# Decoder trunk: prompt attention's probabilities turned on VectorE in blocks of 32, and its value products issued on 32-row tiles

## The chip, the cores and the metric

One core of one Trainium2 chip runs the whole program. The metric is the device time of that core in microseconds (us), the median of three runs. The engines are named as in the profile: PE is TensorE, DVE is VectorE, ACT is ScalarE, POOL is GpSimd, SP is SyncE, which issues most transfers.

## The reference, cut to what matters

Two layers (DEPTH = 2) over 288 tokens: a prompt of 256 and 32 sample tokens (8 sequences of 4). In each layer an input projection feeds four mixers, whose outputs are gated, projected and added, and a feed-forward block follows. The change is inside mixer D, sliding-window attention over the prompt, with 8 query heads, 2 key/value heads (kvh) of width 64 and a window of 128:

```
mask = (d >= 0) & (d < WINDOW) & (kpos >= 0)          # d = query position - key position
p = exp(s - m);  denom = sum(p) + exp(sink - m)
o = einsum('...hgqs,...shd->...qhgd', p / denom, v)
```

Queries 0 to 127 (block 0) see keys 0 to 127; queries 128 to 255 (block 1) see keys 0 to 255; in both only a band of keys is not masked. The change also moves one product of mixer A (gated linear attention), the decay `a_lr @ w_alpha2`, two products per layer whose result goes through bias, abs, exp and log.

## The kernel before, in words

Activations lie with features on partitions and tokens along the free axis, so a product with a weight block gives 128 features x 288 tokens. A weight block is 128 x 1024 in fp32. SP loads it into `raw` (RING = 4 slots), ACT rounds it to `w_hi` (L916), POOL or DVE forms the rest `w_lo` (L1771, L1282), and PE makes three products per 128 rows (L442, L443, L447): 24 for one block, called a tile here. A tile's sum lies in PSUM bank 0 or 1, by turns, until ACT drains it (`drain_z` L921, `drain_gate` L927). PE can begin tile t only when tile t - 2 is drained (`bank_wait`).

A layer begins with 34 tiles of the input projection (0 to 33) and 32 gate tiles (34 to 65). The mixers' small work is threaded between tiles. Each engine has a generator `mixers`, and `yield from at("name")` holds it until the engine has come to the place `STEP["name"]`. On PE place t means that tile t has been issued. On ACT place t means that tile t - 1 has been drained and block t + 3 rounded: ACT's drain of tile 34 comes after all that ACT has to do at place 34. A step whose number lies below that of the step in front of it follows it at once. On each engine everything runs in program order, and a wait holds what is behind it. DVE takes its mixer steps in order too, with pieces of the depthwise convolution (L1365, 31 taps in two halves) between them by `CONV_RUNS`.

Around the change, in both layers, before:
- PE after tile 35, all in one burst: the sample probabilities turned (L539, L541), block 0's probabilities turned (L546, 8 transposes), block 1's (L555, 16, of which the second 8 wait until ACT has copied block 0's out of banks 2 and 3), sample values (L564, L570), prompt values (L579 and L583, six products of 512 columns into banks 4 and 5), the decay product (L591, banks 2 and 3), and the tokens of mixer A's values turned (L457, L602).
- ACT at place 34: the last exponentials of block 1, the copies of the turned sample probabilities (L1014, L1015), then of the prompt ones (L1019, L1021, L1023, 128 x 1024 each). At place 36: `smp_od` (L1026), `prompt_od` (L1033, L1034), half of the convolution's output (`conv_out`, L954 and L957, which waits for DVE's first half), then the decay (L1041 bias, L1044 to L1046).
- DVE: after each exponential it scales the probabilities (`softmax_out`, L1414), then goes on with the convolution; the first half of it must be done for ACT's L957.
- SP: nothing for attention in this stretch, only weight loads (L342).

```
                pe.wait_ge(E("probs1_copied"), l1)
                pe.wait_ge(E("tok_copied"), l1)
                ...
                for a in range(2):
                    for kvh in range(2):
                        r = slice(64 * kvh, 64 * kvh + 64)
                        mm = pe.matmul(ps[r, 5, :], vt[:, a, r], prob1_t[:, a, 512 * kvh:512 * kvh + 512],
```

Of the kernel before, what the change touches and what calls it, by code (L numbers as in the profile page):

```python
# [23 lines left out]
DEPTH, D_MODEL, SEQ, DEC_B, DEC_T, PAST = 2, 1024, 256, 8, 4, 2048  # L24
# [3 lines left out]
P = 128  # L28
TS = DEC_B * DEC_T
T = SEQ + TS  # L30
KC = D_MODEL // P
# [56 lines left out]
for _name, _n in (("eps6", 1), ("eps5", 1), ("heads", TS), ("of_head", P), ("ident", P), ("upper", P), ("band", 2 * P),  # L88
# [12 lines left out]
    exp0=20, exp1=25, probs_turned=21, probs_copied=31, prompt_pv=26, prompt_od=25, smp_scores=27, conv0=35,  # L101
    conv1=48, exp_s=33, probs_s_turned=35, probs_s_copied=32, smp_pv=26, smp_od=36, decay_in=24, decay_log=22,
# [4 lines left out]
    in1=66, in2=66, in3=73, v_turn=3, k_turn=42, probs1_turned=0)  # L107
# [32 lines left out]
def trunk_program(nc, dram):  # L140
# [3 lines left out]
    with ctx:  # L144
# [71 lines left out]
        prob0_t = prob_t[:, 0:1024]  # L216
        prob1_t = prob_t[:, 1024:3072].rearrange("p (a n) -> p a n", a=2)
# [115 lines left out]
        def _(sp):  # L333
            def row(name, i):
                return dram[name][i:i + 1].rearrange("a p n -> (a p) n")

            def load(src, g, units):

                slot = g % RING
                if g >= RING:  # L340
                    wait_lo(sp, g - RING)
                sp.dma_start(raw[:, slot, 0:units * UNIT], src).then_inc(raw_in[slot], 16)  # L342
# [35 lines left out]
            for l in range(DEPTH):  # L378
                g0 = l * BLOCKS
                for b in range(NZ):  # L380
                    if g0 + b > 1:
                        load(row("w_z", l * NZ + b), g0 + b, 8)
                    if l == 0 and b in (4, 7, 10, 14, 18):
                        small_loads(0, (4, 7, 10, 14, 18).index(b))
                    if b in (24, 30):

                        old, new = ("cache_k", "k_sample") if b == 24 else ("cache_v", "v_sample")
                        sp.dma_start(dram[new][l:l + 1].rearrange("a b t n -> (a b) t n")[:, 0:WIN - DEC_T, :],
                                     dram[old][l:l + 1].rearrange("a b t n -> (a b) t n")[:, DEC_T:WIN, :])\
# [45 lines left out]
        def _(pe):  # L435
# [33 lines left out]
            def mixers(l, l1):  # L469
# [73 lines left out]
                yield from at("probs_turned")  # L543
                pe.wait_ge(E("probs0"), l1)
                for h in range(8):
                    mm = pe.transpose(ps[:, 2 + h // 4, (h % 4) * P:(h % 4 + 1) * P], prob0[:, h, :], c("ident"))  # L546
                mm.then_inc(E("probs0_turned"), 1)
                yield from at("probs1_turned")
                pe.wait_ge(E("probs1"), l1)
                for a in range(2):  # L550
                    if a:
                        pe.wait_ge(E("probs0_copied"), l1)
                    for h in range(8):
                        kvh, j = h // 2 % 2, 2 * (h // 4) + h % 2
                        mm = pe.transpose(ps[:, 4 - 2 * a + kvh, j * P:(j + 1) * P],  # L555
                                          prob1[:, h, a * P:(a + 1) * P], c("ident"))
                    mm.then_inc(E("probs1_turned"), 1)
# [17 lines left out]
                pe.wait_ge(E("probs1_copied"), l1)  # L575
                pe.wait_ge(E("tok_copied"), l1)
                for kvh in range(2):
                    r = slice(64 * kvh, 64 * kvh + 64)
                    pe.matmul(ps[r, 4, :], vt[:, 0, r], prob0_t[:, 512 * kvh:512 * kvh + 512], start=True, stop=True)  # L579
                for a in range(2):  # L580
                    for kvh in range(2):
                        r = slice(64 * kvh, 64 * kvh + 64)
                        mm = pe.matmul(ps[r, 5, :], vt[:, a, r], prob1_t[:, a, 512 * kvh:512 * kvh + 512],  # L583
                                       start=a == 0, stop=a == 1)
                mm.then_inc(E("prompt_pv"), 1)
                yield from at("decay_in")

                pe.wait_ge(E("lr_ready"), l1)
                pe.wait_ge(small_in, l1 * 48)
                for k in range(2):  # L590
                    mm = pe.matmul(ps[:, 2 + k, 0:T], w_a2[:, k * P:(k + 1) * P], lr[:, :], start=True, stop=True)  # L591
                mm.then_inc(E("decay_in"), 1)
# [306 lines left out]
        def _(act):  # L899
# [60 lines left out]
            def mixers(l, l1):  # L960
# [34 lines left out]
                for blk, src, sums in ((0, prob0, "exp0"), (1, prob1, "exp1")):  # L995
# [21 lines left out]
                yield from at("probs_copied")  # L1017
# [15 lines left out]
                act.activation(z[:, D_Q:D_Q + 4, 0:P], ps[:, 4, :].rearrange("p (j q) -> p j q", j=4), ACT.Copy)  # L1033
                act.activation(z[:, D_Q:D_Q + 4, P:SEQ], ps[:, 5, :].rearrange("p (j q) -> p j q", j=4), ACT.Copy)\  # L1034
                    .then_inc(E("prompt_od"), 1)
# [3 lines left out]
                act.wait_ge(E("decay_in"), l1)  # L1039
                for k in range(2):  # L1040
                    ins = act.activation(e_last[:, k, :], ps[:, 2 + k, 0:T], ACT.Identity, bias=p("b_alpha", k))  # L1041
                ins.then_inc(E("decay_y"), 1)
                act.wait_ge(E("decay_y"), l1)
                link(act.activation(e_pos, e_last, ACT.Abs), l)  # L1044
# [221 lines left out]
        def _(dve):  # L1266
# [150 lines left out]
            def mixers(l, l1, conv_steps):  # L1417
# [42 lines left out]
                softmax_out(l, l1, slice(0, 8), prob0, "probs0")  # L1460
                yield
# [4 lines left out]
                softmax_out(l, l1, slice(8, 16), prob1, "probs1")  # L1466
                yield
# [5 lines left out]
                link(dve.tensor_scalar(bcum, e_last, 0.0, None, ALU.min), l)  # L1473
# [474 lines left out]
```

## Time and profile before

| | |
|---|---|
| median of 3 runs | 1085.18 us (1085.07 to 1085.5) |
| span of the profiled execution | 1083.3 us, first to last instruction |
| time that lies around the span | 1.9 us (1085.18 less 1083.3) |
| PE busy | 1077.8 us, 99% |
| DVE / ACT / POOL busy | 704.7 / 592.6 / 452.5 us |
| TensorE clock granted | 1.000 over the span |
| packets, bytes moved | 62492, 181.46 MB |

The page gives no time of the profiled execution beside its span; the runs' median stands for it. An engine's busy time is an average over stages with different limits; the chain that ended last tells which engine the end waited for. In the chain, one fp32 product shows as two records, a transpose as one.

### The profile page before, as it was taken

Reading aid. Unit: us, or ns where it says so; the run is one execution under the profiler, and the core shown is the slowest. Engines: PE = TensorE matmul, PEld = TensorE weight load, DVE = VectorE, ACT = ScalarE, POOL = GpSimd, SP = SyncE. Lnnn points to the kernel's source line nnn. Section 1 sums busy time; section 2 is a strip of 40 time slices with the busy share of each in tenths; the row PEclk is TensorE's granted clock in tenths of the full one; section 3 lists DMA queues with packets and bytes.
Section 4 is the critical chain, followed back from the end, with each engine's and each line's share of the span. In section 5 each row is a group of like instructions: output and inputs, shape, how many; then the busy total and the mean of one; then the engine's idle time right before and its main releaser. Section 6 shows DMA issues by size and latency. Waiting matters only on the chain.

```text
span 1083.3 us, 20521 instructions
## 1 busy us (share of the span) xinstructions
PE 1077.8 (99%) x8563; PEld 1054.7 (97%) x8563; DVE 704.7 (65%) x1019; ACT 592.6 (55%) x900; POOL 452.5 (42%) x251
## 2 busy tenths in 40 slices
PE   9999999999999999999999999999999999999999
PEld 8999989999999999999999998999999999999998
DVE  7698689565875555555549756795567765555543
ACT  6655674778455444444446456657765464444431
POOL 2777655673732111101177866656737221111000
PEclk9999999999999999999999999999999999999999
DMA  8755444454555765555544545534454655455552
GB/s 266 280 174 164 148 141 133 122 153 155 175 171 191 209 204 190 170 164 171 178 152 155 168 154 152 155 118 139 154 156 155 213 174 175 157 169 163 178 170 85
DMA packets 62492, 181.46 MB, mean 168 GB/s; under 512 B 16544, under 2 KB 19232, under 8 KB 61728
## 3 DMA queue, kind: packets, MB, share of 16 engines
q1 hardware_dynamic: 61392, 176.07, 52.8%
q10 hardware_dynamic: 1008, 4.08, 1.0%
q8 instruction: 68, 1.11, 0.4%
q14 instruction: 24, 0.20, 0.1%
HBM read 174.90 MB, written 7.27 MB: 168 GB/s over the span
## 4 chain that ended last, share of the span: by engine, by line
PE 98%; DMA 1%; ACT 0%; POOL 0%; DVE 0%; SPq 0%; issue 0%; POOLq 0%
PE ps L442 31%; PE ps L447 30%; PE ps L443 30%; DMA x<-in_x 1%; PE ps L462 0%; PE ps L640 0%; PE ps L533 0%; PE ps L758 0%; PE ps L583 0%; PE ps L457 0%; PE ps L661 0%; PE ps L652 0%; PE ps L591 0%; PE ps L499 0%; PE ps L729 0%; PE ps L485 0%
## 5 line engine op out<-in xcount | busy, mean ns | idle before, releaser
L442 PE MATMUL ps<-x_hi,w_hi 128*128 128x288 f32 x1952 | 582.9, 299 | 1.4 <-DVE x_lo L1297 0.5
L443 PE MATMUL ps<-x_lo,w_hi 128*128 128x288 f32 x1952 | 575.8, 295 | 0.0
L447 PE MATMUL ps<-x_hi,w_lo 128*128 128x288 f32 x1952 | 574.0, 294 | 0.0
L916 ACT ACTIVATE w_hi<-raw 128x1024 fp32r<-128x1024 f32 x314 | 325.8, 1051 | 143.9 <-PE ps L447 128.5
L1771 POOL TENSOR_TENSOR w_lo<-raw,w_hi 128x1024 fp32r<-128x1024 f32 x129 | 332.3, 2588 | 161.7 <-ACT w_hi L916 161.1
L442 PEld LDWEIGHTS ps<-x_hi,w_hi 128*128 128x128 f32 x1952 | 365.8, 187 | 9.2 <-issue 6.2
L447 PEld LDWEIGHTS ps<-x_hi,w_lo 128*128 128x128 f32 x1952 | 367.5, 188 | 0.0
L443 PEld LDWEIGHTS ps<-x_lo,w_hi 128*128 128x128 f32 x1952 | 366.5, 188 | 0.4
L1282 DVE TENSOR_TENSOR w_lo<-raw,w_hi 128x1024 fp32r<-128x1024 f32 x185 | 232.1, 1256 | 119.0 <-ACT w_hi L916 119.0
L1795 POOL TENSOR_TENSOR work<-work,rs 128x288 f32<-128x288 f32 x44 | 35.8, 814 | 237.8 <-ACT work L1243 237.8
L447 PE MATMUL ps<-h_hi,w_lo 128*128 128x288 f32 x352 | 104.4, 296 | 0.0
L442 PE MATMUL ps<-h_hi,w_hi 128*128 128x288 f32 x352 | 104.0, 296 | 0.0
L443 PE MATMUL ps<-h_lo,w_hi 128*128 128x288 f32 x352 | 102.6, 292 | 0.0
L1365 DVE SCALAR_TENSOR_TENSOR ps<-hist_p,prm,ps 128x256 f32<-128x256 f32 x240 | 96.7, 481 | 0.3
L1243 ACT ACTIVATE work<-work 128x288 f32<-128x288 f32 x44 | 19.6, 445 | 107.8 <-DVE work L1726 107.8
L1790 POOL TENSOR_TENSOR zg<-zg 128x288 f32<-128x288 f32 x48 | 53.1, 1130 | 48.6 <-DVE zg L1686 48.5
L921 ACT ACTIVATE zg<-ps,prm 128x288 f32<-128x288 f32 x52 | 25.9, 499 | 79.9 <-PE ps L447 79.9
L1756 POOL TENSOR_TENSOR work<-work 128x288 f32<-128x288 f32 x21 | 25.7, 1225 | 100.2 <-ACT work L1150 100.2
L443 PEld LDWEIGHTS ps<-h_lo,w_hi 128*128 128x128 f32 x352 | 67.1, 191 | 0.0
L442 PEld LDWEIGHTS ps<-h_hi,w_hi 128*128 128x128 f32 x352 | 66.1, 188 | 0.0
L447 PEld LDWEIGHTS ps<-h_hi,w_lo 128*128 128x128 f32 x352 | 66.0, 187 | 0.0
L927 ACT ACTIVATE zg<-ps,prm 128x288 f32<-128x288 f32 x64 | 31.7, 496 | 56.9 <-PE ps L447 56.7
(258 smaller groups left out, 1053.9 us busy)
## 6 DMA issues: line engine op xcount, KB each, us to landing
raw<-in_w_up SPq DMA_DIRECT2D x88, 512.0 KB, 4.0
raw<-in_w_z SPq DMA_DIRECT2D x66, 512.0 KB, 3.7
raw<-in_w_gate SPq DMA_DIRECT2D x64, 512.0 KB, 3.5
raw<-in_w_branch SPq DMA_DIRECT2D x32, 512.0 KB, 3.5
raw<-in_w_down SPq DMA_DIRECT2D x32, 512.0 KB, 3.6
raw<-in_w_out SPq DMA_DIRECT2D x16, 512.0 KB, 3.5
raw<-in_w_down SPq DMA_DIRECT2D x16, 384.0 KB, 3.3
kv<-in_state ACTq DMA_DIRECT2D x2, 1024.0 KB, 4.8
```

The costliest lines, as they stand in the source:

```text
L442: pe.matmul(out, wh, rh, start=start, stop=False)
L443: pe.matmul(out, wh, rl, start=False, stop=False)
L447: return pe.matmul(out, w_lo[:, slot, u * UNIT:(u + 1) * UNIT], rh, start=False, stop=stop)
L916: act.activation(w_hi[:, slot, :], raw[:, slot, :], ACT.Copy).then_inc(hi_done, 1)
L921: ins = act.activation(z[:, t, :], ps[:, t % 2, 0:T], ACT.Identity, bias=p("b_in", t))
L927: act.activation(gate[:, t, :], ps[:, t % 2, 0:T], ACT.Identity, bias=p("b_gate", t)).then_inc(bank_free[t % 2], 1)
L1282: dve.tensor_tensor(w_lo[:, slot, :], raw[:, slot, :], w_hi[:, slot, :].bitcast(f32), ALU.subtract)\
L1365: ins = dve.scalar_tensor_tensor(out=acc, in0=src, scalar=w, in1=acc, op0=ALU.mult, op1=ALU.add)
L1756: pool.tensor_tensor(sq[:, 0, :], sq[:, 0, :], sq[:, k, :], ALU.add).then_inc(squares, 1)
L1771: pool.tensor_tensor(w_lo[:, slot, :], raw[:, slot, :], w_hi[:, slot, :].bitcast(f32), ALU.subtract).then_inc(lo_pool, 1)
L1790: pool.tensor_tensor(gate[:, d, :], gate[:, d, :], gate[:, t, :], ALU.add).then_inc(summed, 1)
L1795: pool.tensor_tensor(gate_s[:, k % 2, :], gate_s[:, k % 2, :], rs[:, :], ALU.mult).then_inc(gate_ready, 1)
```

## The change

Block 0's and block 1's probabilities are turned by two DVE instructions, which transpose each 32 x 32 block in place: keys then lie on partitions only within a group of 32, and a head's 128 queries are spread over the four row groups. So the values are laid out to match (`v_rows`, by 16 small transfers on SP's queue per layer, 32 partitions each), and every product takes 32 rows (queries' group q), 64 columns of values and 128 moving columns (4 heads x 32 queries), writing bank 2 + q. Only key groups inside the band are used: 30 (q, key group) pairs, two kvh each. The transposes on PE and ACT's three copies go; the decay product and its bias move ahead, between tile 35 and tile 36; sample and prompt values come after tile 36, and mixer A's values are turned after tile 37. `decay_y` and `v_rows` lie in gate tiles not yet in use.

```
-    exp0=20, exp1=25, probs_turned=21, probs_copied=31, prompt_pv=26, prompt_od=25, ...
-    conv1=48, exp_s=33, probs_s_turned=35, probs_s_copied=32, smp_pv=26, smp_od=36, decay_in=24, decay_log=22,
+    conv1=48, exp_s=33, probs_s_turned=35, probs_s_copied=32, smp_pv=36, smp_od=36, decay_in=24, decay_log=22,
-    in1=66, in2=66, in3=73, v_turn=3, k_turn=42, probs1_turned=0)
+    in1=66, in2=66, in3=73, v_turn=37, k_turn=42)
 # SP
+                def value_rows(q):
+                    for j in range(4):
+                        sp.dma_start(v_rows[TS * q:TS * q + TS].rearrange("p (a j) n -> p a j n", j=4)[:, :, j, :],
+                                     vt[TS * j:TS * j + TS, :, :]).then_inc(E("v_rows_in"), 16)
                 for b in range(4 * KC):
                     load(row("w_gate", l * 4 * KC + b), g0 + G0 + b, 8)
+                    if b == 0:
+                        sp.wait_ge(E("tok_copied"), l + 1)
+                    if b < 2:
+                        value_rows(2 * b)
+                        value_rows(2 * b + 1)
 # PE, after tile 35: 24 transposes go, the decay product comes here; after tile 36:
+                pe.wait_ge(E("probs0_turned"), l1)
+                pe.wait_ge(E("probs1_turned"), l1)
+                pe.wait_ge(E("decay_y"), l1)
+                pe.wait_ge(E("v_rows_in"), l1 * 256)
+                for turn in range(9):
+                    for q in range(4):
+                        keys = [(0, k) for k in range(q + 1)] + [(1, k) for k in range(q, q + 5)]
+                        if turn >= len(keys):
+                            continue
+                        rows = slice(TS * q, TS * q + TS)
+                        blk, k = keys[turn]
+                        for kvh in range(2):
+                            r = slice(64 * kvh, 64 * kvh + 64)
...
+                            mm = pe.matmul(out, v_rows[rows, k, r], probs, start=k == (q if blk else 0),
+                                           stop=k == (q + 4 if blk else q))
 # ACT, place 34
-                act.wait_ge(E("probs0_turned"), l1)
-                act.activation(prob0_t, ps[:, 2:4, :], ACT.Copy).then_inc(E("probs0_copied"), 1)
-                act.wait_ge(E("probs1_turned"), 2 * l + 1)
-                act.activation(prob1_t[:, 0, :], ps[:, 4:6, :], ACT.Copy)
-                act.wait_ge(E("probs1_turned"), 2 * l + 2)
-                act.activation(prob1_t[:, 1, :], ps[:, 2:4, :], ACT.Copy).then_inc(E("probs1_copied"), 1)
+                act.wait_ge(E("decay_in"), l1)
+                for k in range(2):
+                    ins = act.activation(decay_y[:, k, :], ps[:, 2 + k, 0:T], ACT.Identity, bias=p("b_alpha", k))
+                ins.then_inc(E("decay_y"), 1)
 # DVE
                 softmax_out(l, l1, slice(0, 8), prob0, "probs0")
+                dve.wait_ge(E("probs0"), l1)
+                dve.transpose(prob0_t, prob0).then_inc(E("probs0_turned"), 1)
...
                 softmax_out(l, l1, slice(8, 16), prob1, "probs1")
+                dve.wait_ge(E("probs1"), l1)
+                dve.transpose(prob1_t, prob1).then_inc(E("probs1_turned"), 1)
```

## Rows read from the trace of the kernel before

**Rows 1.** The page: busy time by engine, and the chain's share by engine.
```profile
PE 1077.8 (99%) x8563; PEld 1054.7 (97%) x8563; DVE 704.7 (65%) x1019; ACT 592.6 (55%) x900; POOL 452.5 (42%) x251
...
PE 98%; DMA 1%; ACT 0%; POOL 0%; DVE 0%; SPq 0%; issue 0%; POOLq 0%
```

**Rows 2.** Windows: the four tiles before layer 0's burst; busy per engine, clock, DMA share.
```profile
119.90:132.90 13.00, 13.00 (x100) 13.00 (x99) 6.88 (x14) 9.19 (x28) 9.47 (x5) 1.00 0.54 164
```

**Rows 3.** Chain in order of time, layer 0's burst: start us, us, what.
```profile
133.05 0.22 PE ps L539 x2
...
133.49 0.89 PE ps L546 x8
...
134.40 1.03 ACT work L1019
...
135.48 1.09 PE ps L555 x8
136.57 0.36 PE ps L564 x4
...
137.98 0.90 PE ps L579 x4
138.88 1.72 PE ps L583 x8
140.59 1.17 PE ps L591 x4
141.76 1.01 PE ps L457 x32
...
143.80 0.14 PE ps L442
```

**Rows 4.** Chain in order of time, 32 products of 32*64 32x128, and a tile's first record.
```profile
226.10 1.14 PE ps L729 x63
227.24 0.33 PE ps L442
```

**Rows 5.** Timeline of ACT: start us, us, what, idle before it and what ended it.
```profile
133.80 0.36 ACT L1015 ACTIVATE zg<-ps 32x256 f32<-32x256 f32 x1
...
140.64 0.60 ACT L1033 ACTIVATE zg<-ps 128x512 f32<-128x512 f32 x1 [0.17 <-PE ps L583]
...
142.11 0.96 ACT L954 ACTIVATE zg<-zg,prm 128x32 f32<-128x32 f32 x4 [0.38 <-DVE ps L1365]
...
143.69 0.89 ACT L1041 ACTIVATE work<-ps,prm 128x288 f32<-128x288 f32 x2
...
146.04 0.69 ACT L1046 ACTIVATE work<-work 128x576 f32<-128x576 f32 x1
147.03 0.50 ACT L927 ACTIVATE zg<-ps,prm 128x288 f32<-128x288 f32 x1 [0.30 <-PE ps L447]
```

**Rows 6.** Timeline of DVE: layer 0's probabilities and convolution, then layer 1's convolution.
```profile
125.88 1.56 DVE L1411 TENSOR_TENSOR small<-small 128x2 f32<-128x2 f32 x1 [7.82 <-ACT small L1002]
...
131.94 2.29 DVE L1414 TENSOR_TENSOR work<-work,small 128x2048 f32<-128x2048 f32 x1
134.15 7.92 DVE L1365 SCALAR_TENSOR_TENSOR ps<-hist_p,prm,ps 128x256 f32<-128x256 f32 x20
...
160.09 1.86 DVE L1492 SCALAR_TENSOR_TENSOR qz<-zg,work 64x576 f32<-64x576 f32 x2 [2.97 <-ACT work L1053]
...
670.11 6.36 DVE L1365 SCALAR_TENSOR_TENSOR ps<-hist_p,prm,ps 128x256 f32<-128x256 f32 x16
```

**Rows 7.** Timeline of DVE: a permutation within groups of 32 partitions, and a two-operand pass.
```profile
80.66 1.81 DVE L1428 STREAM_SHUFFLE work<-zg 128x1440 f32<-128x1440 f32 x1
...
86.03 3.75 DVE L1430 TENSOR_TENSOR zg<-zg,cst 128x1440 f32<-128x1440 f32 x1
```

**Rows 8.** SP: its loads of gate blocks (ns of one, first and last start), and L388.
```profile
L342 SPq DMA_DIRECT2D raw<-in_w_gate x13: 327/328/328, 106.3 to 157.4; - x13
...
72.31 0.80 SPq L388 DMA_DIRECT2D out_k_sample<-in_cache_k  x1
```

More of the change, by code:

```diff
@@ L100 @@
     lr_sums=8, c_gate=8, qk_sq=14, qk_sums=14, qk_rstd=3, qk_turned=15, scores0=25, tok_copied=27, scores1=9,
-    exp0=20, exp1=25, probs_turned=21, probs_copied=31, prompt_pv=26, prompt_od=25, smp_scores=27, conv0=35,
-    conv1=48, exp_s=33, probs_s_turned=35, probs_s_copied=32, smp_pv=26, smp_od=36, decay_in=24, decay_log=22,
+    exp0=20, exp1=25, prompt_pv=26, prompt_od=25, smp_scores=27, conv0=35,
+    conv1=48, exp_s=33, probs_s_turned=35, probs_s_copied=32, smp_pv=36, smp_od=36, decay_in=24, decay_log=22,
     v_copied=40, decay_exp=35, att_in=41, k_copied=43, gelu=46, chunks=43, smp_old=33, old_out=44, smp_out=47,
@@ L215, in trunk_program @@
         prob1 = prob[:, 1024:3072].rearrange("p (h k) -> p h k", k=2 * P)
-        prob0_t = prob_t[:, 0:1024]
-        prob1_t = prob_t[:, 1024:3072].rearrange("p (a n) -> p a n", a=2)
+        prob0_t = prob_t[:, 0:1024].rearrange("p (h k) -> p h k", k=P)
+        prob1_t = prob_t[:, 1024:3072].rearrange("p (h k) -> p h k", k=2 * P)
+        v_rows = zg[:, NZ + 4 * KC - 4:NZ + 4 * KC, :].rearrange("p a t -> p (a t)")[:, 0:1024]\
+            .rearrange("p (c n) -> p c n", n=P)
+        decay_y = zg[:, NZ + 3 * KC:NZ + 3 * KC + 2, :]
         c_free = zg[:, C_G:C_G + 4, :].rearrange("p a t -> p (a t)")
@@ L542, in mixers @@
                 mm.then_inc(E("probs_s_turned"), 1)
[L543 to L557, printed above, removed]
+                yield from at("decay_in")
+                pe.wait_ge(E("shift1"), l1)
+                pe.wait_ge(E("lr_ready"), l1)
+                pe.wait_ge(small_in, l1 * 48)
+                for k in range(2):
+                    mm = pe.matmul(ps[:, 2 + k, 0:T], w_a2[:, k * P:(k + 1) * P], lr[:, :], start=True, stop=True)
+                mm.then_inc(E("decay_in"), 1)
                 yield from at("smp_pv")
@@ L574, in mixers @@
                 yield from at("prompt_pv")
[L575 to L584, printed above, removed]
@@ L585, in mixers @@
-                mm.then_inc(E("prompt_pv"), 1)
[L586 to L592, printed above, removed]
+                pe.wait_ge(E("probs0_turned"), l1)
+                pe.wait_ge(E("probs1_turned"), l1)
+                pe.wait_ge(E("decay_y"), l1)
@@ new lines, in mixers @@
+                pe.wait_ge(E("v_rows_in"), l1 * 256)
+                heads0 = prob0_t.rearrange("p (v j) k -> p v j k", v=2)
+                heads1 = prob1_t.rearrange("p (i v u) k -> p v i u k", v=2, u=2)
+                for turn in range(9):
[7 more added lines that the diff above has]
+                            r = slice(64 * kvh, 64 * kvh + 64)
+                            if blk:
+                                probs = heads1[rows, kvh, :, :, TS * k:TS * k + TS]
+                                out = ps[r, 2 + q, P:2 * P].rearrange("p (i u n) -> p i u n", i=2, u=2)
+                            else:
+                                probs = heads0[rows, kvh, :, TS * k:TS * k + TS]
+                                out = ps[r, 2 + q, 0:P].rearrange("p (j n) -> p j n", j=4)
+                            mm = pe.matmul(out, v_rows[rows, k, r], probs, start=k == (q if blk else 0),
+                                           stop=k == (q + 4 if blk else q))
@@ L1016, in mixers @@
                     .then_inc(E("probs_s_copied"), 1)
-                yield from at("probs_copied")
-                act.wait_ge(E("probs0_turned"), l1)
-                act.activation(prob0_t, ps[:, 2:4, :], ACT.Copy).then_inc(E("probs0_copied"), 1)
-                act.wait_ge(E("probs1_turned"), 2 * l + 1)
-                act.activation(prob1_t[:, 0, :], ps[:, 4:6, :], ACT.Copy)
-                act.wait_ge(E("probs1_turned"), 2 * l + 2)
-                act.activation(prob1_t[:, 1, :], ps[:, 2:4, :], ACT.Copy).then_inc(E("probs1_copied"), 1)
+                act.wait_ge(E("decay_in"), l1)
+                for k in range(2):
+                    ins = act.activation(decay_y[:, k, :], ps[:, 2 + k, 0:T], ACT.Identity, bias=p("b_alpha", k))
+                ins.then_inc(E("decay_y"), 1)
                 yield from at("smp_od")
@@ L1032, in mixers @@
                 act.wait_ge(E("prompt_pv"), l1)
-                act.activation(z[:, D_Q:D_Q + 4, 0:P], ps[:, 4, :].rearrange("p (j q) -> p j q", j=4), ACT.Copy)
-                act.activation(z[:, D_Q:D_Q + 4, P:SEQ], ps[:, 5, :].rearrange("p (j q) -> p j q", j=4), ACT.Copy)\
-                    .then_inc(E("prompt_od"), 1)
+                for blk in range(2):
+                    ins = act.activation(
+                        z[:, D_Q:D_Q + 4, blk * P:(blk + 1) * P].rearrange("p j (q n) -> p q j n", q=4),
+                        ps[:, 2:6, blk * P:(blk + 1) * P].rearrange("p q (j n) -> p q j n", j=4), ACT.Copy)
+                ins.then_inc(E("prompt_od"), 1)
                 yield from at("conv0")
@@ L1038, in mixers @@
                 yield from at("decay_log")
[L1039 to L1042, printed above, removed]
                 act.wait_ge(E("decay_y"), l1)
-                link(act.activation(e_pos, e_last, ACT.Abs), l)
+                link(act.activation(e_pos, decay_y, ACT.Abs), l)
                 link(act.activation(e_pos, e_pos, ACT.Exp, scale=-1.0), l)
@@ L1472, in mixers @@
                 dve.wait_ge(E("decay_y"), l1)
-                link(dve.tensor_scalar(bcum, e_last, 0.0, None, ALU.min), l)
+                link(dve.tensor_scalar(bcum, decay_y, 0.0, None, ALU.min), l)
                 dve.wait_ge(E("decay_log"), l1)
```

## The prediction

> **What bounds the kernel now.** I read first the page's busy times and the shares of its chain [rows 1]: PE is busy 99% of the span and holds 98% of the chain, so the kernel is as long as what PE is given to do plus the little it waits. DVE, ACT and POOL are busy 65, 55 and 42%, so work moved to them is free only where they have an idle stretch ahead of the moment PE needs them. Next a window of plain tiles [rows 2]: 13.00 us hold about 100 products, 0.133 us each, and 24 of them make a tile of 3.2 us; the granted clock is 1.00, which is 2.4 GHz. Then the chain in order of time through layer 0's burst after tile 35 [rows 3]: the reader sees 10.75 us (133.05 to 143.80), all PE but one piece of ACT. Layer 1's burst repeats it 535.96 us later (the convolution piece that follows the scaling starts at 134.15 and 670.11) [rows 6]. Last the timelines of ACT and DVE around it [rows 5, 6], because once the burst is cut, tiles 36 to 38 need banks that only ACT frees.
>
> **What goes from PE.** L546, the wait for ACT's first copy, and the half of L555 behind it: 133.49 to 136.57, 3.08 us. The six value products of 512 columns: 137.98 to 140.59, 2.61 us [rows 3]. That is 5.69 us a layer. ACT loses three copies, the first of which shows as 1.03 us [rows 3].
>
> **What comes to PE.** 30 pairs x 2 kvh = 60 products, two records each as all fp32 products here: 120 records of form 32*64 32x128. The trace has this form, with the row group and then the column half turning over innermost and one bank per row group, as in the new loop: 32 products, 63 records seen of 64, in 1.14 us, 17.8 ns a record [rows 4]. 120 x 17.8 = 2.1 us. In the last three turns only three, two and one row groups are left, so less overlaps: 24 of the records; at 27 ns each for those, 0.2 us more. I take 2.3 us. Bounds: below 2.1. Above, the same form without a change of row group (L564, 4 records in 0.36 us, 90 ns each) gives 10.8 us; I stay with L729, which is the same form in the same order. Other strides in the moving operand cost nothing I can show.
> Each burst also costs an entry: a tile's first record takes 0.33 us after L729 [rows 4], where one inside a tile takes 0.14 [rows 3], so 0.2. There are now three bursts for one: 0.4 us.
> PE alone would gain 5.69 - 2.3 - 0.4 = 3.0 us a layer.
>
> The Trainium skill (TensorE: Matmul & The Clock Gate, section "Wait — 56ns, not 53.3ns?") speaks against my price: a matmul's start-to-start never drops below about 25 ns however small it is. L729's records come at 17.8 ns, so on this form the trace does not agree. An estimate from the page's floor is 120 x 25 = 3.0 us for the products instead of 2.1 to 2.3.
>
> **Where ACT takes part of it back: tile 36.** Tile 36 needs bank 0, which ACT frees by draining tile 34, and ACT does that only after all of its place 34. Before, the burst of 10.75 us hid this. Now PE has 0.44 us of sample transposes and the decay product, 1.17 us (L591) [rows 3], and wants tile 36 at 133.49 + 1.17 = 134.66. ACT can only then begin the bias it now has at place 34 (two of L1041, 0.89 us), and then the drain (0.50 us, of which 0.1 overlaps) [rows 5]: 134.70 + 0.89 + 0.40 = 136.0. PE stands 1.35 us, idle that the kernel before does not have. Tile 36, with an entry of 0.2, ends at 136.04 + 3.4 = 139.4. Sample values take 136.57 to 137.98, 1.41 us [rows 3]: 140.85. The new products: 143.15.
>
> **Tile 38.** PE goes on: entry 0.2, tile 37 3.2, then L457 and L602 (141.76 to 143.80, 2.04 us) [rows 3]: tile 38 is wanted at 148.6. It needs ACT's drain of tile 36, behind all of place 36: the two output copies (140.64 to about 141.7, 1.1 us, with L954 in layer 0 held 0.38 more), then from L954's start at 142.11 to L1046's end at 146.73, 4.62 us, less L1041's 0.91 which moved: 3.71 us [rows 5]. After the products end at 143.15: copies to 144.3, plus 3.71 = 148.0, drain (0.4 more) 148.4. PE comes at 148.6, so in layer 1 ACT is just in time.
>
> **DVE's two transposes.** The trace has none. The nearest row is the shuffle within 32 partitions, single operand, fp32: 1440 elements in 1.81 us; plain passes of DVE take (2.29 us for 2048) about the same per element [rows 6, 7]. For 2048 I take 2.45 us, for 1024 1.4 us. Bounds: below nothing, above the slow two-operand pass, 1440 elements in 3.75 us, scaled 5.3 us [rows 7]. Block 0's lies in DVE's idle 7.82 us before the sample probabilities [rows 6]: free. Without that cover 1.4 us would go into what follows. Block 1's starts at 134.25, right behind its scaling; PE needs it at 140.85, DVE has it at 136.7: free for the products, up to 6.5 us of length. But behind it in DVE's order stands the first half of the convolution, for which ACT's L954 waits. In layer 0 it ended at 134.15 + 7.92 = 142.07 and now ends at 144.5, later than the 144.3 at which ACT is ready: L954 begins at 144.55, tile 38's bank is free at 148.7, and with the 0.2 of restart it stands as if begun at 148.9. In layer 1 the piece is 6.36 us [rows 6], 1.56 shorter, and ends in time.
> The Trainium skill (Vector Engine (DVE) Microarchitecture Reference, "3.8 The reshape front-end and per-opcode configuration") lets the 32 x 32 transpose run at one element per cycle per lane; an estimate with the 0.96 GHz of VectorE: DVE Perf Modes, Specifications, is 2.13 us for 2048 elements and 0.3 us less delay in layer 0. No trace here shows a transpose.
>
> **The sum.** Before, tile 38 began at 143.80 + 6.4 = 150.2. Layer 0: 150.2 - 148.9 = 1.3 us. Layer 1: 150.2 - 148.6 = 1.6 us. Together 2.9 us; the span 1083.3 becomes 1080.4, and with the 1.9 us around it 1082.3. That is 1085.18 - 2.9, 0.27%.
>
> **Behind it.** DVE's path to the attention factors of mixer A starts about 2.4 us later (L957's end) and is due 1.3 us earlier; the idle there is 2.97 us [rows 6], so at worst 0.8 us a layer come through. I expect its other waits to swallow that and cost it at nothing, but keep 1.6 us for the range.
> **SP.** It waits for `tok_copied`, behind which stands only the load of block 35, and issues 16 transfers a layer in two groups. An issue is 0.33 us for a plain load and 0.80 for a three-dimensional one [rows 8]: 2.6 to 6.4 us a group, against 3.2 us a tile. Block 34's load is issued at 106.3; ACT rounds that block three tiles ahead of PE, at about 117 (133.05 less two tiles is tile 34, less three more). With some 4 us to land that leaves about 7 us of cover for either group, so nothing. The rows of values are needed only at 140.85. If the groups ran together at the upper price, 12.8 us, block 36 could come some 3 us late: once per layer.
>
> **Rivals.**
> - Wider spacing: the products with changing strides go at L457's 31.6 ns a record (32 in 1.01 us; 141.76 on [rows 3]) instead of 17.8. The products take 3.8 us, 1.5 more; both layers are then led by PE, gain 0.1 each: 1085.0. The mechanism is a fixed price per record, whatever runs beside it. For it: the last turns have little to overlap. Against it: L729. At 25 ns (3.0 us) tile 38 moves by 0.7 us to 149.3, a gain of 0.9 a layer: 1083.4; the skill's floor, cited above, is this case.
> - Slower: the row groups don't overlap, since products accumulate over several passes, which L729 doesn't. At 90 ns, 10.8 us, 8.5 more: each layer loses 8.5 - 1.6 = 6.9 us, 1099.0. It decides from 32 ns a record (3.9 us) on, and is past 0.2% from 42 ns.
> - The transpose at 5.3 us: layer 0's convolution ends at 147.4, tile 38 stands as if begun at 151.7, 1.5 us lost; layer 1's at 145.8, and nothing gained: 1086.7. For it: other DVE passes doubled. Against: the shuffle did not.
> - ACT never holds PE, because it frees banks earlier than I read: 3.0 us x 2 gained, 1079.2. Against it: program order at place 34.
> - DVE late behind, or a weight load late: 1083 to 1085.
>
> **Numbers.** Chances: forecast 0.56, with its own range 1080.8 to 1083.7; wider spacing 0.14; transpose long 0.09; no hold by ACT 0.06; no overlap 0.06; late behind 0.09. What a measurement here tells from no change is 0.2%, 2.2 us, so faster means below 1083.0. Four fifths of the forecast's own range lie there, 0.45, with the ACT case 0.51, and some of the spacing case (25 ns and less) and of the late cases bring 0.58. Slower: no overlap 0.06 and the upper ends of the transpose and late cases, 0.11. Same 0.31. The range leaves out the ACT case and the case of no overlap: 1080.2 to 1086.7.
>
> **What would show it.** PE waits about 1.35 us for ACT's drain at tile 36 in both layers; for tile 38 only layer 0 waits, 0.1 to 0.3 us, with L954 released by DVE; the 120 records take 2.1 to 2.5 us; the long transpose takes 2.3 to 2.6 us; the stretch from the first sample transpose to tile 38's beginning shrinks from 17.15 us to about 15.8 and 15.6. I am wrong if the records stand above 30 ns, the transposes above 4 us, if PE waits anywhere after tile 38 where it didn't, or if the granted clock falls below 1.00 at the new gap; each tile at 1.2 GHz would cost 3.2 us more.

## The result and the profile after

| | before | after |
|---|---|---|
| median, same chip | 1085.12 us (4 runs, 1084.98 to 1085.5) | 1101.47 us (4 runs, 1100.05 to 1102.09) |
| ratio | 1 | 1.0148, 95% interval 1.0136 to 1.016 |
| span of the profiled execution | 1083.3 us | 1099.4 us |
| mean granted clock | 1.000 | 0.992 |

The forecast was 1082.3 us with a range up to 1086.7. The kernel became 16 us slower. The first lines to read are the page's, against [rows 1]: busy time by engine, and the chain's share by engine.

```profile
PE 1075.4 (98%) x8731; PEld 1056.2 (96%) x8731; DVE 724.1 (66%) x1023; ACT 586.4 (53%) x894; POOL 454.9 (41%) x251
...
PE 91%; DVE 6%; ACT 1%; DMA 1%; issue 0%; POOL 0%; SPq 0%; ACTq 0%; POOLq 0%
```

PE has less to do than before, yet DVE, which held nothing of the chain, now holds 6% of it. Where it holds PE is in the waits of PE: who waited for whom, us in total, times, longest.

```profile
PE ps L628 <- DVE work L1507: 15.6, 2, 8.2
PE ps L456 <- ACT zg L940: 3.2, 3, 1.5
```

L628 is mixer A's attention factors (L615 before), L1507 is the decayed key `k_neg` that they need (L1495 before). One wait in each layer makes 15.6 us, four tiles behind tile 38, the last that the change was seen to touch. Up to there the kernel does what was forecast. PE's timeline in layer 0 (start us, us, what, idle before and what ended it), against [rows 3] and [rows 4]:

```profile
136.02 0.37 PE L456 MATMUL ps<-x_hi,w_hi 128*128 128x288 f32 x1 [1.47 <-ACT zg L940]
...
140.78 2.31 PE L603 MATMUL ps<-work,zg 32*64 32x128 f32 x120
...
148.74 0.37 PE L456 MATMUL ps<-x_hi,w_hi 128*128 128x288 f32 x1 [0.23 <-ACT zg L940]
...
169.96 1.13 PE L628 MATMUL ps<-qz,work 64*64 64x64 f32 x32 [8.20 <-DVE work L1507]
```

Tile 38 begins at 148.74, forecast 148.9, some 1.3 us ahead of the kernel before (150.03 in the same view). In layer 1 the stretch from the first sample transpose to tile 38 takes 15.3 us, forecast 15.6. The 120 small records take 2.3 us. Then PE runs to 161.76 (169.96 less 8.20), 1.16 us ahead of the start of L615 before (162.92), and stands.

What DVE does in that time is the line of its timeline to compare. First the kernel before (the two exclusive scans, a copy, four differences, a piece of the convolution, `qz`, `k_neg`):

```profile
147.62 1.41 DVE L1478 TENSOR_TENSOR_SCAN work<-cst,work 128x288 f32<-128x288 f32 x2
149.06 2.49 DVE L1480 COPY work<-work 128x576 f32<-128x576 f32 x1
151.59 0.42 DVE L1484 TENSOR_TENSOR work<-work 128x256 f32<-128x256 f32 x1
151.93 2.39 DVE L1486 TENSOR_TENSOR work<-work 128x32 f32<-128x32 f32 x1
...
161.96 0.76 DVE L1495 TENSOR_TENSOR work<-zg,work 128x576 f32<-128x576 f32 x1
```

and the same work after, with the piece of the convolution that comes ahead of it:

```profile
146.24 0.87 DVE L1375 TENSOR_SCALAR ps<-hist_p,prm 128x256 f32<-128x256 f32 x2 [1.75 <-ACT zg L970]
...
149.87 5.66 DVE L1490 TENSOR_TENSOR_SCAN work<-cst,work 128x288 f32<-128x288 f32 x2
155.56 2.49 DVE L1492 COPY work<-work 128x576 f32<-128x576 f32 x1
158.09 2.52 DVE L1496 TENSOR_TENSOR work<-work 128x256 f32<-128x256 f32 x1
...
163.42 5.63 DVE L1504 SCALAR_TENSOR_TENSOR qz<-zg,work 64x576 f32<-64x576 f32 x2
169.06 0.76 DVE L1507 TENSOR_TENSOR work<-zg,work 128x576 f32<-128x576 f32 x1
```

The same two scans take 1.41 us and 5.66 us. `qz` takes 1.86 [rows 6] and 5.63. A difference of 32 columns took 2.39 us already in the kernel before, one of 256 columns 0.42 beside it: a duration that has nothing to do with the size. What the long ones have in common is seen in POOL's timeline, before and after, where it forms `w_lo`:

```profile
148.56 2.68 POOL L1771 TENSOR_TENSOR w_lo<-raw,w_hi 128x1024 fp32r<-128x1024 f32 x1 [4.80 <-ACT w_hi L916]
151.76 2.52 POOL L1771 TENSOR_TENSOR w_lo<-raw,w_hi 128x1024 fp32r<-128x1024 f32 x1 [0.52 <-ACT w_hi L916]
```

and after:

```profile
149.62 10.70 POOL L1783 TENSOR_TENSOR w_lo<-raw,w_hi 128x1024 fp32r<-128x1024 f32 x4 [8.01 <-ACT w_hi L929]
163.27 5.16 POOL L1783 TENSOR_TENSOR w_lo<-raw,w_hi 128x1024 fp32r<-128x1024 f32 x2 [2.96 <-ACT w_hi L929]
```

So far this is a reading: DVE's long passes fall where POOL works, and each is longer by a bit less than one pass of POOL (2.4 us), whatever its own size. The first experiment tests it. Before, POOL's passes come one by one, a tile (3.2 us) apart; after, four follow each other, and the scans start 0.25 us behind the first of them. ACT brings that about (start us, us, what):

```profile
146.10 0.68 ACT L1052 ACTIVATE work<-zg 128x576 f32<-128x576 f32 x1
...
148.50 1.05 ACT L929 ACTIVATE w_hi<-raw 128x1024 fp32r<-128x1024 f32 x1
...
149.83 1.06 ACT L929 ACTIVATE w_hi<-raw 128x1024 fp32r<-128x1024 f32 x1
```

It sits through place 36 (the output copies, L970, the logarithm L1052 to L1054) and rounds two blocks in a row behind it. DVE waits for L970 in the same place, 1.75 us, and then has 3.6 us of work ahead of the scans. So ACT sets both POOL and DVE going, and they meet. In the kernel before, the scans began 0.94 us ahead of POOL's pass (147.62 and 148.56).

The sum for layer 0, by these rows: DVE's scans start 2.25 us later (149.87 against 147.62), last 4.25 us more, `qz` lasts 3.77 more, the pieces between 0.2 less (the copy keeps its turn, a difference has one in either kernel), and the idle of 2.97 us before `qz` [rows 6] is used up: 2.25 + 4.25 + 3.77 - 0.2 - 2.97 = 7.1 us. `k_neg` starts 169.06 - 161.96 = 7.1 us later. Layer 1 loses it in the same places: scans 5.66 us for 1.41, `qz` 3.60 for 1.85 and `k_neg` itself 2.80 for 0.76.

And PE's clock falls. Windows over layer 0 (us, busy per engine, granted clock, DMA share, GB/s):

```profile
162.00:166.00 4.00, 0.00 (x0) 0.00 (x0) 4.00 (x5) 2.53 (x4) 2.73 (x2) 0.84 0.29 115
166.00:170.00 4.00, 0.04 (x4) 0.07 (x5) 3.87 (x4) 0.00 (x0) 2.43 (x1) 0.50 0.62 147
170.00:174.00 4.00, 4.00 (x51) 3.82 (x52) 3.98 (x10) 0.00 (x0) 0.00 (x0) 0.50 0.30 119
174.00:176.00 2.00, 2.00 (x14) 2.00 (x13) 1.90 (x10) 0.00 (x0) 0.00 (x0) 0.75 0.00 0
176.00:178.00 2.00, 2.00 (x34) 1.63 (x34) 0.82 (x4) 1.57 (x3) 0.05 (x1) 1.00 0.00 0
```

PE does nothing from 161.8 to 169.96. The clock is at its lower level (0.50, 1.2 GHz) in the second half of that gap and in the first 4 us behind it, and back at 1.00 from 176. L628 stands 7.04 us later than L615 before (169.96 against 162.92), the next small products L640 9.18 us later than L627 (176.23 against 167.05): the clock costs 2.1 us here. In layer 1 the same pair of numbers, less the 9.18 us that layer 0 had lost, is 5.5 and 7.2 us, 1.8 for the clock. Waits of 15.6 and clock of 3.9, less the 2.9 that the change saves, are 16.6; the span grew by 16.1.

### The profile page after: what moved, and what is told of

Read it like the earlier page. It is cut to its first block, busy times and chain, and to the rows that moved or that the text cites. A ratio compares the mean times of both kernels' runs of the same rounds, so it can differ in the third digit from the quotient of the medians.

```text
span 1099.4 us, 20889 instructions
## 1 busy us (share of the span) xinstructions
PE 1075.4 (98%) x8731; PEld 1056.2 (96%) x8731; DVE 724.1 (66%) x1023; ACT 586.4 (53%) x894; POOL 454.9 (41%) x251
## 4 chain that ended last, share of the span: by engine, by line
PE 91%; DVE 6%; ACT 1%; DMA 1%; issue 0%; POOL 0%; SPq 0%; ACTq 0%; POOLq 0%
PE ps L456 29%; PE ps L461 29%; PE ps L457 28%; DVE ps L1373 2%; DVE work L1490 1%; DVE qz L1504 1%; DMA x<-in_x 1%; DVE work L1496 1%; DVE work L1492 0%; PE ps L476 0%; PE ps L547 0%; DVE work L1507 0%; PE ps L771 0%; PE ps L653 0%; PE ps L674 0%
```

## The experiments

Three theories stood at the start. **T1**: VectorE's passes and GpSimd's passes take turns, and the change moved them onto each other. **T2**: DVE simply has too much to do ahead of the attention factors (its transposes, 3.6 us, stand ahead of the convolution). **T3**, theory 3 in the expectations: the passes are slow because of where the decay's data now lie, or because of the 32 small transfers. Every median is that of a kernel beside runs of the kernel before on the same chip (1085.1 to 1085.3 us).

### GpSimd's work cut out

```diff
+ n = 32 if 40 <= g % BLOCKS <= 45 else SLOT
  pool.wait_ge(hi_done, g + 1)
- pool.tensor_tensor(w_lo[:, slot, :], raw[:, slot, :], ...)
+ pool.tensor_tensor(w_lo[:, slot, 0:n], raw[:, slot, 0:n], ...)
```

> The changed kernel, but POOL forms only 32 of the 1024 columns of w_lo for blocks 40 to 45 (the rest of these low parts is left out, stale data stands there). Theory 1, turn-taking: DVE passes with two SBUF operands and POOL passes do not run at the same time, and DVE's decay chain now meets four POOL passes in a row; then the two scans fall from 5.7 us to 1.4, PE's 8.2 and 7.4 us waits for DVE ahead of the attention factors go below 0.5 us, the clock stays at 1.00, and the time is 1082 to 1083 us. Theory 2, DVE's load: the transposes (3.6 us a layer) make DVE late by themselves; the waits stay at 7 to 8 us, time about 1101. Theory 3, placement: the passes are slow because of where the decay's data now lie or because of the 32 small transfers; scans stay at 5.7 us, time about 1101.

Measured: 1081.74 us (5 runs), ratio 0.9967, 0.9954 to 0.998, clock 1.000. PE no longer waits at L628. DVE's timeline:

```profile
149.93 1.41 DVE L1490 TENSOR_TENSOR_SCAN work<-cst,work 128x288 f32<-128x288 f32 x2
151.37 0.46 DVE L1492 COPY work<-work 128x576 f32<-128x576 f32 x1
...
158.92 1.52 DVE L1504 SCALAR_TENSOR_TENSOR qz<-zg,work 64x576 f32<-64x576 f32 x2 [3.73 <-ACT work L1061]
```

The scans start as late as in the changed kernel (149.93), and nothing comes of it: DVE even idles 3.73 us before `qz`. T1 holds. T2 and T3 fall here, since DVE's transposes, the place of the decay's data and the small transfers are all as in the changed kernel. The forecast of 1082.3 us is about what the change does without the turn-taking.

### The same cut in the kernel before

> The kernel before, with GpSimd forming only 32 of the 1024 columns of w_lo for blocks 40 to 45 of each layer (the rest of those tiles is stale, so the products with them are not the reference's). Theory T1, GpSimd's and VectorE's passes take turns and the loss lies in how they meet in the changed kernel: the kernel before has no TensorE wait for VectorE here, so it gains nothing, 1084.5 to 1085.5 us, although VectorE's copy (2.49 us) and shift pass shrink to about 0.5. Rival: GpSimd's passes cost the kernel before as well, and what the same cut gave in the changed kernel (1081.7 against 1101.5) is partly a gain that any kernel would have had: 1082 or less.

Measured: 1084.5 us (10 runs), ratio 0.9994, 0.9985 to 1.0003: no difference that the interval shows. DVE's copy falls from 2.49 to 0.46 us and the idle before `qz` grows from 2.97 to 7.22. So the kernel before paid for the turns as well, 4.3 us of DVE's time per layer, but out of idle time; the cut is no gain by itself, and the 19.7 us that it gave above are the turns' price (with the clock's fall behind them) in the changed kernel alone. Without POOL's passes the change is worth 1084.5 - 1081.74 = 2.8 us; the forecast said 2.9.

### VectorE's transpose cut out

```diff
- dve.transpose(prob1_t, prob1)
+ dve.transpose(prob1_t[:, :, 0:32], prob1[:, :, 0:32])
```

The rest of `prob1_t` is zeros here.

> The changed kernel, but block 1's transpose turns only 32 of each head's 256 columns (the rest of the turned probabilities is left out: zeros, set in DVE's idle stretch before), 0.4 us in place of 2.3. Theory 1: DVE's chain starts from ACT's L970, which is at most 0.3 us earlier in layer 0 and unmoved in layer 1, so it meets the same POOL passes: PE still waits 7 to 8 us in each layer, time 1099 to 1102. Theory 2: DVE has its 2 us back, the waits go, 1082 to 1086. Theory 3: as theory 1, about 1101.

Measured: 1101.19 us (4 runs), ratio 1.0149, 1.0133 to 1.0164. The transpose takes 0.45 us instead of 2.31, and DVE then idles until ACT's L970; the scans begin at 149.87 as in the changed kernel. So the transpose by itself isn't what makes the scans late: ACT, with its L970, is. That does not clear the transpose: the experiment with the burst put back together, below, shows it on a second path to L970.

### One pass of GpSimd held back

```diff
+ if g % BLOCKS == 41:
+     pool.wait_ge(E("last_diff"), g // BLOCKS + 1)
```

> The changed kernel, whole, with one wait more: POOL's pass for block 41 waits until DVE has done the decay chain (last_diff). Theory 1: the chain is held by one POOL pass at most, so its last part ends about 154.5 us instead of 161.2 in layer 0; POOL's passes 41 to 44 then follow in a row from there and meet the next DVE passes (L1504, L1507) instead, so part of it comes back: PE's wait 1 to 5 us a layer, time 1084 to 1093. Theories 2 and 3: nothing gained, 1101 or more.

Measured: 1095.41 us (4 runs), ratio 1.0088, 1.0071 to 1.0105. DVE's pieces from the scans to the differences end at 155.5 instead of 161.1, but POOL then has five passes in a row, and the next of DVE's passes meet them. The time is above the 1084 to 1093 that was expected. POOL's timeline:

```profile
155.63 13.30 POOL L1785 TENSOR_TENSOR w_lo<-raw,w_hi 128x1024 fp32r<-128x1024 f32 x5 [2.85 <-DVE work L1498]
```

and DVE's:

```profile
159.55 4.34 DVE L1504 SCALAR_TENSOR_TENSOR qz<-zg,work 64x576 f32<-64x576 f32 x2 [1.65 <-ACT work L1061]
163.91 2.80 DVE L1507 TENSOR_TENSOR work<-zg,work 128x576 f32<-128x576 f32 x1
```

PE still waits 4.4 us a layer, and the granted clock was 0.50 from 168 to 170, behind that gap, too. Here putting POOL's work off only moved the meeting elsewhere.

### The burst put back together

```diff
- smp_pv=36, ... v_turn=37
+ smp_pv=35, ... v_turn=35
```

> The changed kernel with one thing undone: the new tokens' products with values and the four transposes of the values go back into the one burst of TensorE at place 35; the decay product stays ahead of them. If the separate bursts, which let ACT sit through tile 36 and round blocks 40 and 41 back to back, bring the meeting of VectorE and GpSimd about, ACT's roundings spread out again, the wait for the attention factors shrinks and the time falls to 1083 to 1090 us. If it is only that VectorE's chain begins later (its transposes, 3.6 us, moved ahead of the convolution's products), the wait of some 8 us at L628 stays and the time is 1098 to 1102.

Measured: 1100.89 us (4 runs), ratio 1.0145, 1.013 to 1.0161. The waits for L1507 are 15.3 us. Scans from 150.22, POOL's four passes from 149.98. Cutting the burst in three is not the cause by itself; ACT rounds the two blocks back to back behind the logarithm in either order. What holds ACT's place 36 has changed, though. ACT's timeline:

```profile
144.87 0.96 ACT L967 ACTIVATE zg<-zg,prm 128x32 f32<-128x32 f32 x4 [4.33 <-DVE ps L1373]
```

PE's products are done early here, and ACT waits 4.33 us for the first half of the convolution, which stands behind DVE's transpose. In the changed kernel both paths, PE's products and DVE's convolution, end within 0.3 us of each other. The kernel with VectorE's transpose cut short takes away the second of them and this one the first, and each keeps the other; both together were not run. That the scans come 2.25 us late is therefore shown to come through ACT's place 36, but not to come from one of the two alone.

### The logarithm ahead

ACT's three passes over the decay (abs, exp, log) go ahead of its copy of the sampled tokens' output, into the 2.74 us in which it waits for L577. DVE begins the scans a few pieces of the convolution earlier:

```diff
- decay_log=22
+ decay_log=36
+ act.wait_ge(E("probs1_turned"), l1)
- CONV_RUNS = (..., 12, 3, ... 11, 2, ...)
+ CONV_RUNS = (...,  9, 6, ...  8, 5, ...)
```

(The three passes stand in the code ahead of `smp_od`.)

> The changed kernel, whole, with ACT's abs, exp and log of the decay moved ahead of its output copies (into its idle 2.7 us while PE is in tile 36), and DVE's decay chain right behind the first half of the convolution instead of three steps into the second. Theory 1: the chain runs at 144.5 to 149 us in layer 0, where POOL has no pass (141.6 to 149.6 in the changed kernel); it takes 4.1 us instead of 12.5, PE waits nowhere over 0.5 us for DVE, tile 38 begins near 148.5 in layer 0 without waiting for ACT: 1081 to 1083 us, faster than both. Theory 2: DVE's work is the same, so its lateness stays: 1097 or more. Theory 3: passes stay slow: scans 5.7 us, 1095 or more.

Measured: 1081.74 us (6 runs), ratio 0.9968, 0.9956 to 0.9979: faster than both kernels, with the whole computation. PE waits nowhere for the attention factors. The scans run from 145.81 in 1.41 us, ahead of POOL's passes at 147.75; two of the differences still meet them:

```profile
145.81 1.41 DVE L1491 TENSOR_TENSOR_SCAN work<-cst,work 128x288 f32<-128x288 f32 x2
...
148.09 2.40 DVE L1499 TENSOR_TENSOR work<-work 128x32 f32<-128x32 f32 x1
150.41 2.66 DVE L1497 TENSOR_TENSOR work<-work 128x256 f32<-128x256 f32 x1
...
158.55 1.86 DVE L1505 SCALAR_TENSOR_TENSOR qz<-zg,work 64x576 f32<-64x576 f32 x2 [0.68 <-ACT work L1062]
```

The last line shows how near the edge it is: 0.68 us of idle is left.

### Towards the 1.45 us at tile 36

> The whole computation. The kernel with ACT's three passes for the decay's logarithm moved ahead, and besides it ACT's copy of the sampled probabilities and its bias of the decay product put one step later (place 33 instead of 32), behind the drain of the tile that place 36 needs. In the last kernel TensorE waited 1.45 us a layer for that drain, because ACT sat 2.30 us in front of it waiting for TensorE itself. If that wait is what is left, it goes: 1081.7 - 2.9 = 1078.8, 1078 to 1080. Rival: the drain goes ahead but GpSimd's passes start earlier too and meet VectorE's scans, which brings back a wait for the attention factors: 1083 or more.

Measured: 1081.56 us (5 runs), ratio 0.9968, 0.9955 to 0.998. The edit is `probs_s_copied=33`. It moved no instruction, so this is the last kernel again: it tells nothing on the drain, only that 1081.7 repeats.

> The last one with the new tokens' products with values and the value transposes in one burst at place 35. If nothing waits any more, where TensorE's bursts stand is worth nothing: the same as the last one within 0.1%, 1078 to 1080 us. If a single burst leaves ACT two drains behind, TensorE waits at the tile behind it: 1080 to 1082.

Measured: 1082.3 us (8 runs), ratio 0.9974, 0.9964 to 0.9984. The edit is `smp_pv=35` and `v_turn=35`. That is the kernel with the logarithm ahead and a single burst: PE waits 1.3 us a layer for ACT's L1042 and 0.8 to issue L603, in place of 1.45 for the drain.

```diff
- probs_s_copied=32
+ probs_s_copied=35
```

> The whole computation. The kernel with ACT's three passes for the logarithm ahead, and ACT's copy of the sampled probabilities at step 35; the value 33 of the kernel named free_early had moved no instruction. Now the drain of the tile that place 36 needs, and the rounding behind it, stand ahead of that copy in both layers, in the 2.30 us in which ACT waited for TensorE. If the wait of 1.45 us a layer is what is left, it goes: 1081.6 - 2.9 = 1078.7, 1078 to 1080. Rival: GpSimd's pass for that block then starts 4 us earlier, meets VectorE's scaling pass (two tiles in SBUF) and sets the transposes back by up to 2.4 us; TensorE then waits for them at place 37, 1080 to 1084.

Measured: 1086.6 us (11 runs), ratio 1.0012, 1.0003 to 1.0021: above both the forecast and the rival. The wait for the drain is gone in both layers. In layer 1 nothing takes its place. In layer 0 the turns are back. DVE's timeline:

```profile
152.38 2.40 DVE L1499 TENSOR_TENSOR work<-work 128x32 f32<-128x32 f32 x1
...
159.39 5.26 DVE L1505 SCALAR_TENSOR_TENSOR qz<-zg,work 64x576 f32<-64x576 f32 x2
```

The last difference costs 2.40 us instead of 0.18, and `qz` starts at 159.39, behind the start of POOL's next two passes (158.87); with the logarithm ahead alone these numbers are 158.55 and 161.08. Now `qz` pays two turns, and the 1.45 us that PE gained have become a wait of 6.32 us. The rival named the scaling pass as the one that would be hit; there it was POOL that waited, which shows the turns from their other side. DVE's timeline:

```profile
131.53 2.29 DVE L1423 TENSOR_TENSOR work<-work,small 128x2048 f32<-128x2048 f32 x1
133.86 2.31 DVE L1479 STREAM_TRANSPOSE work<-work 128x2048 f32<-128x2048 f32 x1
```

and POOL's:

```profile
132.23 3.86 POOL L1784 TENSOR_TENSOR w_lo<-raw,w_hi 128x1024 fp32r<-128x1024 f32 x1 [0.99 <-ACT w_hi L929]
```

POOL's pass, issued while DVE's two-operand pass ran, took 3.86 us: the rest of that pass (1.6 us) and then its own 2.3. The transpose, which reads one tile, ran beside it in its usual 2.31 us.

The same cut of POOL's passes as in the first experiment, in this kernel:

> The kernel named drain_first, with GpSimd forming only 32 of the 1024 columns of w_lo for blocks 40 to 45 (the rest of those tiles is stale, so the products with them are not the reference's). It asks what drain_first would be without the turn-taking. If the 1.45 us a layer are really gone and only the wait of 6.3 us at L628 in layer 0, with the lower clock behind it, hides it, 1086.6 - 6.3 - 2 = 1078.3, 1078 to 1079.5 us. Rival: the wait for the drain was itself a cover for something else in both layers: 1081 to 1082, no better than the kernel with the logarithm ahead.

Measured: 1078.0 us (4 runs), ratio 0.9934, 0.9918 to 0.9949. So the 1.45 us a layer are a real cost, and without the turns they come back in full: PE has no wait for ACT's drains left, where the changed kernel with the same cut (1081.74 us) had 3.1 us of them.

```diff
- att_in=41
+ att_in=42
```

> The whole computation. The kernel named drain_first, with the attention factors (L628, L633) put one place of TensorE later, behind one more tile of 4.8 us. The wait of 6.3 us in layer 0 shrinks to 1.5, so short that the clock may hold, and in layer 1, where nothing waited, nothing changes: 1078.3 + 1.5 = 1080, 1079 to 1082 us. Rival: the attention products are then followed too closely by the turning of the keys and the chunk products, which wait for ACT and VectorE in both layers instead: 1083 or more.

Measured: 1085.91 us (11 runs), ratio 1.0, 0.999 to 1.001, where 1079 to 1082 was expected; one of the runs took 1079.78 us at clock 1.000, the others 1084.9 to 1086.5. The wait in layer 0 is 5.2 us, not 1.5. A tile that runs ahead of the wait also frees a block for ACT to round, and POOL gets one pass more (8.06 us for three where drain_first had 5.16 for two), which `k_neg` then meets: 2.80 us instead of 0.76. The single run at 1079.78 us lies where the expectation put the kernel. It may be an execution in which `qz` got in ahead of POOL; no profile of it was taken, so this isn't shown.

### GpSimd's passes in quarters

```diff
- pool.tensor_tensor(w_lo[:, slot, :], ...)
+ for q in range(4):
+     n = slice(q * (SLOT // 4), (q + 1) * (SLOT // 4))
+     ins = pool.tensor_tensor(w_lo[:, slot, n], ...)
```

> The whole computation. The changed kernel, with each of GpSimd's w_lo passes cut into four passes of 256 columns. Theory T1, a pass of VectorE that reads two tiles in SBUF (or copies) waits for one whole pass of GpSimd, then has its turn: each meeting then costs a quarter of 2.4, some 0.6 us, so the 12.2 us that VectorE's chain lost on the way to the attention factors (scans 4.25, copy 2.03, difference 2.10, qz 3.77) become about 3, under the 9 or so that TensorE can bear: no wait at L628, and 1081 to 1083 us, as with GpSimd's work cut out. Rival: VectorE is locked out as long as GpSimd has passes queued, or the two share a bandwidth, so that cutting the passes changes nothing: 1099 to 1102. In between, 1085 to 1095, if a new start of each quarter costs GpSimd much.

Measured: 1090.22 us (4 runs), ratio 1.0042, 1.0026 to 1.0057. The turns shrink as T1 says, from 4.25 to 0.92 us over the two scans and from 2.03 to 0.35 on the copy, and the waits at L628 are 0.9 us in all. The time lies in the middle range of the expectation, 1085 to 1095, not at 1081. Four quarters take 2.8 us where one pass took 2.4, and in layer 0 POOL has 32 quarters in a row, 26.05 us for eight blocks. Beside the kernel with POOL's work cut out, PE idles 7.1 us more in the profiled run: 3.1 us at its chunk products (L674), 2.1 for DVE's `x_lo`, 1.0 for ACT's drains and the 0.9 at L628; it is also 3.5 us longer busy, at a mean clock of 0.998. The largest wait comes from one pass of DVE that was held for far longer than a quarter. DVE's timeline:

```profile
171.45 6.78 DVE L1527 TENSOR_TENSOR work<-work,cst 128x512 f32<-128x512 f32 x1
```

and POOL's:

```profile
164.60 13.08 POOL L1785 TENSOR_TENSOR w_lo<-raw,w_hi 128x256 fp32r<-128x256 f32 x18
```

It ended 0.5 us after the last of POOL's 18 quarters, as if locked out while POOL had work queued; PE's chunk products then waited 3.1 us, and the granted clock was 0.50 from 183 to 186, behind that wait. Why this pass did not get its turn between two quarters as the others did, stays open.

## Why the prediction was wrong, by its own steps

- **What goes from and comes to PE**: right. 120 records in 2.3 us, forecast 2.3 (18.7 ns from one to the next). The Trainium skill's floor of 25 ns, which the prediction cites, does not hold for this form.
- **Tile 36**: right. 1.47 us of wait, forecast 1.35.
- **DVE's two transposes**: 2.31 and 1.25 us, forecast 2.45 and 1.4.
- **Tile 38**: right. Wait 0.23 us in layer 0, begun at 148.74, forecast 148.9.
- **SP**: right. Its two groups of eight transfers took 5.76 and 5.08 us to issue, inside the 2.6 to 6.4 of the forecast, and PE waited for no weights.
- **Behind it**: this is the step that failed. It said that DVE's path to the attention factors starts 2.4 us later and is due 1.3 us earlier, that the idle there is 2.97 us, and "at worst 0.8 us a layer come through", and then it priced the step at nothing because "its other waits" would swallow it, without naming one. Measured, PE waited 8.2 and 7.4 us there, and the lower clock behind it cost 3.9 us more. The start was 2.25 us late, as forecast. The error was to carry DVE's durations over unchanged. They belonged to a phase: the copy of 2.49 us and the 32-column difference of 2.39 us contain a pass of POOL each. The scans, 1.41 us, had slipped in ahead of it. A shift of 2.25 us put them on the other side, and they and `qz` cost 8.0 us more in layer 0. With POOL's passes taken away the step's answer is right (1081.74 us).
- **The clock**: the prediction named a fall at a new gap as a way to be wrong, at 3.2 us a tile. It came behind a gap that it did not forecast, and cost 2.1 and 1.8 us. The price was high: at 0.50 the products came 0.24 us apart, not twice 0.133, so a tile costs 2.6 us more by these rows.
- **Rivals**: "late behind", 1083 to 1085 us, is the right place, but at most 2.7 us over the forecast where 19.2 were measured. The rivals that led further to the slow side, row groups that don't overlap and the long transpose, were both wrong (18.7 ns a record, 2.31 us). The range was far too narrow on that side, since it priced delay as delay alone.

The rows gave warning: [rows 7] show a two-operand pass of 1440 elements in 3.75 us beside a single-operand one in 1.81, and [rows 6] 1.56 us for a pass of two columns (L1411). The prediction took the first for a rate ("other DVE passes doubled") and passed over the second. POOL's timeline of the kernel before would have told:

```profile
85.28 2.98 POOL L1771 TENSOR_TENSOR w_lo<-raw,w_hi 128x1024 fp32r<-128x1024 f32 x1 [0.80 <-ACT w_hi L916]
...
125.01 2.42 POOL L1771 TENSOR_TENSOR w_lo<-raw,w_hi 128x1024 fp32r<-128x1024 f32 x1 [0.47 <-ACT w_hi L916]
```

The pass of 3.75 us (from 86.03) started while POOL's first one ran, to 88.26, and ended 1.5 us behind it; the pass of two columns (from 125.88) ended with POOL's second, at 127.4. The Trainium skill has the rule (SBUF — State Buffer, section "Who interferes with whom"): a VectorE instruction with two inputs in SBUF contends with a GpSimd instruction that reads SBUF, a copy can as well, and whoever starts first holds the shared ports for its whole instruction. The trace agrees: scans 1.41 us with POOL's work cut and 5.66 with it, and the transpose, with one input, 2.31 us beside a whole pass of POOL.

## What to carry to other kernels

Before costing a shift of some microseconds at nothing, list the passes of VectorE behind it whose duration doesn't fit their size, and GpSimd's passes in the same window: slack must cover the delay plus about one GpSimd pass (2.4 us here, of which 1.9 to 2.2 were lost each time) for each two-operand pass or copy that could now fall behind one; here four more did than before. Where both are started by one event of ACT, try to move that event for one of them, as with the logarithm here, and look at the idle that is left. And a wait of TensorE of the lengths seen at L628 (4.4 to 8.2 us) is to be priced with the slower clock behind it. By the distance from the attention factors to the next small products (L628 to L640, against 4.1 us in the kernel before) that was 1.4 to 2.8 us in the kernels whose place for them is unchanged.

## What the runs showed of the hardware that was not expected

- Turns, not shared bandwidth: 1.9 to 2.2 us are added to a VectorE pass of 32, 256, 288 or 576 columns alike, and GpSimd's quarters cut that to 0.35 to 0.55. One pass (128x512, 6.78 us) doesn't fit that and is not explained.
- Products of 32 rows over four row groups keep 18.7 ns a record over 120 records, although they accumulate and their number per turn falls off at the end.
- The granted clock fell to 0.50 not only at the gap of 8.2 us but also at gaps of 4.4 and 3.1 us; with the waits of 1.5 us at tile 36 alone (the logarithm ahead) the mean over the span was 1.000.
- A kernel can stand on an edge: the one with the attention factors a tile later ran at 1084.9 to 1086.5 us ten times and at 1079.8 once.
